# One output projection per attention layer, its inputs kept in device memory, in a two-layer streaming encoder

## What was changed

The attention outputs of the first seven tiles of each layer (actr in float32 and its low part actl in bfloat16, 128 x 1152 each) are stored to device memory by the sync engine ("spill"). When the last projection of the layer has read h, they are loaded back into h and hl, seven of eight blocks ("restore"); the last tile writes its output straight into the eighth block. In the last tile, 56 steps ("P", eight units of seven k-blocks) accumulate the output projection of the seven tiles in PSUM, from the fourth query block on, and each unit is added to the residual once; the eighth tile's part is a tail of eight products after the tile, over two sets of three banks. The step "OUT" is gone from every tile. The k-blocks of the next tile's projections are spread anew: a fifth of them stand ahead of the first scores ("lead"), and where only q is to be projected none stand in the last stream group ("late" 0). The hardware loop of the odd layer is written out.

```diff
@@ -854,44 +854,44 @@
     return P * (CACHE_B[kind] + 1)
 
 
-def tile_steps(kind, fill, out, keys):
-
-
-    outs = [("OUT", n) for n in range(KT)] if out else []
-    steps = [("KT",), ("VT",), ("CQ",)] + outs[0:1] + [("CK",)] + outs[1:2] + [("VS",)] if keys else [("CQ",)] + outs[0:2]
-    last = 0 if kind == "A" else 1
-    body = []
+def tile_steps(kind, fill, last, keys):
+
+
+    lead = 0 if last else 10
+    late = 0 if fill == "q" else 1
+    body = [("KT",), ("VT",), ("CQ",), lead, ("CK",), lead, ("VS",), lead] if keys else [("CQ",), 3 * lead]
+    steps = []
+    pair = 0 if kind == "A" else 1
     for u in range(QB + 1):
 
 
         scored = u < QB
 
-        one, two = ((outs[2:4], outs[4:5]), (outs[5:6], outs[6:8]))[u] if u < 2 and out else ([4], [4])
+        one, two = ([0], [0]) if last and u < 3 else ([4], [4])
         body += [("FA", u - 1)] if u else []
         body += ([("S", u, 0)] if scored else [("QZ", 0)]) + ([("V", u - 2)] if u > 1 else [])
         body += [("KR",)] if u == 0 and keys else []
         turned, finished = [("T", u - 1, 0)] if u else [], [("N", u - 2)] if u > 1 else []
         body += finished + one + turned if kind == "A" else turned + finished + one
         body += ([("S", u, 1)] if scored else []) + ([("O", u - 2)] if u > 1 else [])
-        body += ([("T", u - 1, 1)] if u and last else []) + two
+        body += ([("T", u - 1, 1)] if u and pair else []) + two
     body += [("V", QB - 1)]
     for g in range(2):
-        u = QB + g
-        body += [("K", g, 0), ("K", g, 1), 3, ("N", u - 1), ("SK", g, 0), ("K", g, 2), ("O", u - 1), 2, ("SK", g, 1),
-                 ("K", g, 3), ("SK", g, 2), 1, ("SK", g, 3), ("VH", g, 0), ("VH", g, 1), ("X", u), 9, ("FA", u),
-                 ("VI", g, 0), ("VI", g, 1)] + ([("QZ", 1)] if g == 0 else []) + \
-                [("T", u, 0), 4, ("PV", g, 0), ("VH", g, 2), ("VI", g, 2), ("PV", g, 1), ("VH", g, 3), ("VI", g, 3),
-                 ("PV", g, 2), 1, ("PV", g, 3), ("V", u)]
-    body += [4, ("N", QB + 1), 4, ("O", QB + 1)]
+        u, x = QB + g, late if g else 1
+        body += [("K", g, 0), ("K", g, 1), 3 * x, ("N", u - 1), ("SK", g, 0), ("K", g, 2), ("O", u - 1), 2 * x,
+                 ("SK", g, 1), ("K", g, 3), ("SK", g, 2), x, ("SK", g, 3), ("VH", g, 0), ("VH", g, 1), ("X", u), 9 * x,
+                 ("FA", u), ("VI", g, 0), ("VI", g, 1)] + ([("QZ", 1)] if g == 0 else []) + \
+                [("T", u, 0), 4 * x, ("PV", g, 0), ("VH", g, 2), ("VI", g, 2), ("PV", g, 1), ("VH", g, 3),
+                 ("VI", g, 3), ("PV", g, 2), x, ("PV", g, 3), ("V", u)]
+    body += [4 * late, ("N", QB + 1), 4 * late, ("O", QB + 1)]
     total = sum(s for s in body if isinstance(s, int))
-    todo = [("F", name, k) for name in fill for k in range(KT)]
+    todo = [("P", n, k) for n in range(KT) for k in range(KT - 1)] if last else \
+        [("F", name, k) for name in fill for k in range(KT)]
     seen = sent = 0
     turn, later = [], []
     for s in body:
         if not isinstance(s, int):
             steps.append(s)
-            if s == ("OUT", KT - 1):
-                turn = [("W",)]
             continue
         seen += s
         upto = -(-len(todo) * seen // total)
@@ -900,12 +900,17 @@
             turn, later = later, []
         steps += todo[sent:upto]
         for f in todo[sent:upto]:
-            if f[2] == KT - 1:
+            if unit_ends(f):
                 turn += [("W",)]
-                later += [("R", f[1])] if f[1] != "v" else []
+                later += [("R", f[1])] if f[1] in ("q", "k") else []
         sent = upto
     assert sent == len(todo)
     return steps + turn + later
+
+
+def unit_ends(s):
+
+    return s[0] == "F" and s[2] == KT - 1 or s[0] == "P" and s[2] == KT - 2
 
 
 def first_steps():
@@ -923,8 +928,8 @@
         if n + 1 < len(tiles):
             fill = "qkv" if new_kv(*tiles[n + 1]) else "q"
         out.append((k, T, fill, c))
-        c += len(fill) + (n > 0)
-    return out, c + 1
+        c += len(fill)
+    return out, c + KT + 1
 
 
 AB_CHUNKS = plan("AB")[1]
...
@@ -1014,25 +1021,19 @@
 
         def run(eng, do):
 
-            do_steps(do, "A" if not odd else "C", T0 - 1, first_steps(), cb, 0)
-            if not odd:
-                for n, (kind, T, fill, c) in enumerate(tiles):
-                    do_steps(do, kind, T, tile_steps(kind, fill, n > 0, new_kv(kind, T)), cb + c, 0)
-            else:
-                do_steps(do, "C", T0, tile_steps("C", "qkv", False, True), cb + 3, 0)
-                with eng.Fori(T0 + 1, T0 + 7) as T:
-                    do_steps(do, "C", T, tile_steps("C", "qkv", True, True), cb + 6, 2 * (T - T0 - 1), loop=True)
-                do_steps(do, "C", T0 + 7, tile_steps("C", "", True, True), cb + 30, 0)
-
-        def do_steps(do, kind, T, steps, c, turns, loop=False):
-            if loop:
-                do("LOOP", kind, T, (0,), c, turns)
+            do_steps(do, "A" if not odd else "C", T0 - 1, first_steps(), cb)
+            for kind, T, fill, c in tiles:
+                do_steps(do, kind, T, tile_steps(kind, fill, T == TL, new_kv(kind, T)), cb + c)
+
+        def do_steps(do, kind, T, steps, c):
             for s in steps:
-                do(s[0], kind, T, s, c, turns)
-                if s == ("OUT", KT - 1) or s[0] == "F" and s[2] == KT - 1:
+                do(s[0], kind, T, s, c, 0)
+                if unit_ends(s):
                     c += 1
-            if loop:
-                do("END", kind, T, (0,), c, turns)
+
+        def act_of(T):
+
+            return (h[:, 7, :], hl[:, 7, :]) if T == TL else (actr[:, :], actl[:, :])
 
         def next_tile(kind, T):
 
@@ -1084,9 +1085,12 @@
                 return w_in[:, :, bass.ds(off, P)]
 
             def do(what, kind, T, s, c, turns):
-                if s == ("OUT", 0):
-                    row = (T - 1 - (8 if odd else 0)) * P
-                    ring.load(sp, c, w_out[bass.ds(row, P), :], turns)
+                if what == "P" and s[2] == KT - 2:
+                    ring.load(sp, c, w_out.rearrange("(k p) n -> p k n", p=P)[:, :, s[1] * P:(s[1] + 1) * P], 0,
+                              ("p (k n) -> p k n", dict(k=KT)))
+                    if s[1] == 1:
+                        spill(T - 1)
+                        restore()
                 elif what == "F" and s[2] == KT - 1:
                     nk, nT = next_tile(kind, T)
                     src = w_cols(s[1], nk, nT)
@@ -1101,6 +1105,27 @@
                         sp.dma_start(both[:, :, 1, :], src).then_inc(ring.landed[sl], 16)
                     else:
                         ring.load(sp, c, src, turns, ("p (k n) -> p k n", dict(k=KT)))
+                    if s[1] == "q" and T > T0:
+                        spill(T - 1)
+
+            def spill(T):
+
+                t = T - T0
+                if T == TL - 1:
+                    sp.wait_ge(S.spilled, sb_ + 32 * t)
+                sp.wait_ge(S.act_low, un(T, UNITS - 1))
+                sp.dma_start(G.act_high_dram[t], actr[:, :].bitcast(F32)).then_inc(S.spilled, 16)
+                sp.dma_start(G.act_low_dram[t], actl[:, :]).then_inc(S.spilled, 16)
+
+            def restore():
+
+                ring.done(sp, cb + tiles[-1][3] - 1)
+                for t in range(7):
+                    if t == 6:
+                        sp.wait_ge(S.restored, sb_ + 32 * 6)
+                        sp.wait_ge(S.spilled, sb_ + 32 * 7)
+                    sp.dma_start(h[:, t, :].bitcast(F32), G.act_high_dram[t]).then_inc(S.restored, 16)
+                    sp.dma_start(hl[:, t, :], G.act_low_dram[t]).then_inc(S.restored, 16)
 
             run(sp, do)
             ring.load(sp, cb + total - 1, w_out[7 * P:8 * P, :])
@@ -1277,10 +1302,8 @@
                             else:
                                 pe.wait_ge(S.k_evac, kv(nk, nT) + 1)
                         elif name == "q":
-                            if first:
-                                pe.wait_ge(S.v_rows, n + 1)
-                            else:
-                                pe.wait_ge(S.out_evac, 3 * KT * T)
+                            pe.wait_ge(S.v_rows, n + 1)
+                            pe.wait_ge(S.q_evac, nT)
                         elif name == "k":
                             pe.wait_ge(S.q_evac, nT + 1)
                         else:
@@ -1307,8 +1330,21 @@
                         dst = t_banks[:, t * P:(t + 1) * P] if t < QB else ps[:, 7, 3 * P:4 * P]
                         mm = pe.transpose(dst, F["k"][:, t * P:(t + 1) * P], ident)
                     mm.then_inc(S.k_turned, 1)
-                elif what == "OUT":
-                    out_piece(T - 1, s[1], c, turns)
+                elif what == "P":
+                    j, k = s[1:]
+                    w, wl = ring.ready(pe, c) if k == 0 else (ring.w[c % 2][:, :], ring.wl[c % 2][:, :])
+                    if j == k == 0:
+                        pe.wait_ge(S.v_rows, n + 1)
+                        pe.wait_ge(S.q_evac, T + 1)
```

(115 more changed lines are left out.)

## The program it belongs to

```python
def odd_mixer(h, pos, table, w_in, w_out, cache):
    b, t = h.shape[:2]
    q, k, v = [z.reshape(b, t, C_HEADS, HEAD_DIM) for z in jnp.split(h @ w_in, 3, axis=-1)]
    if cache is None:
        o = band_prompt(q, k, v, table)
    else:
        ...
        o = relbias_core(q, k_all, v_all, table, pos, kpos, None)
    return o @ w_out, (k_new, v_new)

def reference(...):
    ...
    for l in range(DEPTH):
        hp, gp = ada_norm(xp, c_prompt, ada_w[l, 0], ada_b[l, 0], norm_g[l, 0])
        ...
        xp = xp + gp * yp
        xs = xs + gs * ys
        ... # norm, conv_ffn and a second residual
```

## Where the time went without the edit

| | |
|---|---|
| time, median of 3 runs | 4458.58 us (4450.2 to 4459.65) |
| profiled execution | 4433.75 us |
| its span | 4432.2 us |
| granted TensorE clock, mean | 0.902 |
| TensorE busy | 3820.0 us (86%) |
| VectorE busy | 2300.9 us (52%) |
| ScalarE busy | 1365.6 us (31%) |

### One profiled run, no edit

How to read it: one execution, slowest core, us unless ns; L and a number is a source line. 1 busy time by engine, 2 the same in 40 slices (tenths; PEclk the granted TensorE clock), 3 DMA queues, 4 the chain that set the end, 5 groups by cost and what they waited for, 6 DMA issues and landing times. The chain is left out here.

```text
span 4432.2 us, 58538 instructions
## 1 busy us (share of the span) xinstructions
PE 3820.0 (86%) x21708; PEld 2203.2 (50%) x22097; DVE 2300.9 (52%) x3748; ACT 1365.6 (31%) x2652; POOL 467.1 (11%) x997
## 2 busy tenths in 40 slices
PE   6868887887877999999968888888887699999996
PEld 3535455544443555555535555555555455555553
DVE  4554554545546555555454554555544555555554
ACT  5533333333333212122223333333342322222222
POOL 0002122212120000000001111112111000000000
PEclk9887888878768999999989989999996799999998
DMA  7611122201001111111102332223311111111111
GB/s 294 249 47 57 40 63 70 59 25 38 26 21 41 40 43 43 44 39 39 33 24 80 94 99 59 77 78 99 99 44 63 46 44 39 48 39 43 39 39 43
DMA packets 200133, 277.97 MB, mean 63 GB/s; under 512 B 23984, under 2 KB 157721, under 8 KB 199286
## 3 DMA queue, kind: packets, MB, share of 16 engines
q1 hardware_dynamic: 170422, 164.42, 11.4%
q0 software_dynamic: 29504, 110.77, 8.3%
HBM read 250.80 MB, written 51.56 MB: 68 GB/s over the span
## 5 line engine op out<-in xcount | busy, mean ns | idle before, releaser
L95 PE MATMUL psum<-h,ffn_high 128*128 128x512 f32 (+1 forms) x2112 | 1037.3, 531 | 47.2 <-DVE hl L464 47.2
L97 PE MATMUL psum<-hl,ffn_high 128*128 128x512 bf16 (+1 forms) x2028 | 617.1, 337 | 0.0
L99 PE MATMUL psum<-h,ffn_low 128*128 128x512 bf16 (+1 forms) x2066 | 579.5, 332 | 2.9
L95 PE MATMUL psum<-actr,ffn_high 128*128 128x512 f32 (+1 forms) x1056 | 517.0, 530 | 15.7 <-DVE actl L797 15.7
L95 PEld LDWEIGHTS psum<-h,ffn_high 128*128 128x128 f32 x2112 | 409.9, 194 | 133.8 <-issue 44.1
L97 PEld LDWEIGHTS psum<-hl,ffn_high 128*128 128x128 bf16 x2112 | 206.5, 98 | 432.6 <-issue 374.0
L774 DVE TENSOR_SCALAR y<-u,cvT 128x1168 f32<-128x1168 f32 x88 | 78.2, 888 | 530.0 <-ACT u L725 530.0
L95 PE MATMUL psum<-h,attC_high 128*128 128x512 f32 (+1 forms) x576 | 287.0, 538 | 37.1 <-DVE hl L464 23.2
L97 PE MATMUL psum<-actl,ffn_high 128*128 128x512 bf16 (+1 forms) x1012 | 307.9, 337 | 0.0
L99 PE MATMUL psum<-actr,ffn_low 128*128 128x512 bf16 (+1 forms) x1034 | 290.3, 332 | 1.5
L95 PE MATMUL psum<-h,attAB_high 128*128 128x512 f32 (+1 forms) x480 | 261.3, 584 | 31.7 <-DVE hl L464 23.4
(11 more groups left out here) (406 smaller groups left out, 8486.6 us busy)
## 6 DMA issues: line engine op xcount, KB each, us to landing
ada_raw<-in_ada_w SPq DMA_DIRECT2D x48, 1024.0 KB, 8.2
ffn_raw<-in_w_up SPq DMA_DIRECT2D x88, 512.0 KB, 3.9
ffn_raw<-in_w_down SPq DMA_DIRECT2D x44, 512.0 KB, 3.4
raw_C<-in_cache_c_k POOLq DMA_DIRECT2D x64, 256.0 KB, 6.4
raw_C<-in_cache_c_v POOLq DMA_DIRECT2D x64, 256.0 KB, 3.4
out_ck_s<-in_cache_c_k POOLq DMA_DIRECT2D x8, 1984.0 KB, 9.5
out_cv_s<-in_cache_c_v POOLq DMA_DIRECT2D x8, 1984.0 KB, 15.4
attC_raw<-in_w_in_odd SPq DMA_DIRECT2D x24, 512.0 KB, 3.9
```

Source lines behind the costliest of these rows:

```text
L95: return pe.matmul(out, w, x[:, lo:hi], start=first and start, stop=last and stop, skip_group_check=True)
L97: return pe.matmul(out, top(w), xl[:, lo:hi], start=first and start, stop=last and stop, skip_group_check=True)
L99: return pe.matmul(out, wl, top(x[:, lo:hi]), start=first and start, stop=last and stop, skip_group_check=True)
```

## Measured

New time over old: 1.0198, so slower.

The changed kernel takes 4546.95 us (median of 4 runs, 4538.32 to 4548.26), the kernel before 4459.08 us (also 4 runs); the ratio is 1.0198, with a 95% interval of 1.018 to 1.0216. It is slower by about 88 us where 40 us less was forecast. The profiled executions differ by 4536.8 - 4432.2 = 104.6 us. That is more than the medians differ by, since the profiled execution of the kernel before (4433.75 us) is faster than every other one of that kernel on record, the next of which took 4438.88 us. Differences of spans against it come out 10 to 17 us too large.

A forecast was written before the change was run, and what follows sets the result against it. In-order TensorE was taken to set the attention stages' pace, with 75 us waiting for the residual on VectorE. Odd layer -35 and even layer -5 us sum to -40, from 4458.6 to 4418 us, range 4355 to 4475.

The forecast's parts named there:

- The last tiles cost 35 and 55 us more: Last tile of each layer: the moved projection blocks add a net 35 us in the odd layer, 55 us in the even.
- the clock would come back there: Last odd tile: filler brings the granted clock from 0.54 back near 0.90, hiding part of 88 us of work.
- An ordinary odd tile shrinks from 140 to 129 us, seven by 70 us, and the even ones by 60: Seven odd tiles before the last: 6 x 11 + 6 = 70 us less; seven even tiles: 60 us less.
- loads in bulk are inside these figures: Both layers: bulk loads and less filler elsewhere were counted within the layer figures, with no size of their own.
- the 135 us read for the first odd tile: First odd tile, with no projection in it: taken as 2477 - 2342 = 135 us, against 140 us for the six after.
- K-blocks ahead of the first scores bring the tile down further: Start of an ordinary odd tile: with k-blocks ahead of the first scores it was expected to take about 129 us.
- The other side: Both layers: softmax chain limits ordinary tiles' saving to about 70 us, last tiles grow 50 each; about 4490 us; slower 0.21.
- its 6 us a tile: Ordinary tiles, in the case for a slower kernel: they save only the 6 us seen between first and later tiles.

## Afterwards

### Why the prediction was wrong

**The main cause.** The changed kernel is 88 us slower by the medians (4546.95 against 4459.08 us) and 105 us by the profiled executions. The largest avoidable part, 77 us, comes from the order of one queue. The stores of a tile's output stand in the sync engine's queue between the first and the second weight load of the next projections. A store waits for the last output of its tile, up to 132.1 us in the odd layer, and the loads behind it wait with it, although the buffers of the next two were free: in a kernel with the stores moved, the load ahead of the store went out 43 us before it (2723.53 and 2766.94). In the changed kernel the loads land after the tile's start, where ScalarE needs them next in its order: it waited 36.6 + 5.7 us in the even layer and 17.1 us in the odd one, for weights that it never waited for before, and TensorE idled behind it. With nothing changed but the place of the stores, two loads later, those waits were gone, an ordinary odd tile went from 140.8 to 133.1 us, the fourteen ordinary tiles together by 37.5 + 37.5 = 75 us, and the kernel from 4546.95 to 4469.94 us, from 1.98% over the time before to 0.50% (0.35 to 0.65). With the stores and loads left out altogether it took 4462.0 us, so the 12.4 MB out and 12.4 MB back by themselves cost some 8 us. The Trainium skill, in DMA: Bandwidth & Descriptors, section Anatomy of one DMA — SWDGE (gpsimd) path, has a rule that bears on it: a semaphore wait happens on the issuing sequencer before dispatch, and the DMA engines do not wait. The trace agrees for the sync engine's queue: three loads were issued within 8 us, right behind the stores.

The rest is the change itself: the work that it gathers makes the two last tiles 96 us longer, and the ordinary tiles give back 69 us of that once the queue is put right.

Step by step:

- *The last tiles cost 35 and 55 us more.* Right: 37 and 58 us. With 48 of the 56 added blocks left out they fell by 32 and 42 us. Also right was that the clock would come back there: 0.66 to 0.90 in the last odd tile, and the same in the last even one. The clock and gaps that the blocks filled hid about half of 48 x 1.6 = 77 us.
- *An ordinary odd tile shrinks from 140 to 129 us, seven by 70 us, and the even ones by 60.* This is the step that failed. They moved by +1 and +5 us: 75 us were lost by the queue's order, and the rest is the next point. I put the transfers inside a lump ("loads in bulk are inside these figures"), with no term for a wait, and never asked which load stood behind which wait in the queue that issues them. The fault could be seen in the diff: the store is between two loads of a ring that is filled a tile ahead.
- *The rest of the same step was twice too large.* With the queue put right, the ordinary tiles save 36.5 us in the odd layer and 32.4 us in the even one, of 70 and 60 foretold; an odd tile takes 133.1 us, not 129. The forecast of 129 us was worked out from no row: it lay 6 us under the 135 us read for the first odd tile, which has no projection in it, and the k-blocks ahead of the scores were to bring that. The 135 was itself misread. It ran to the first residual update, at 2477.4, which stands 2.6 us inside the second tile; from the cast of q at 2343.4 to the next at 2474.8 the first tile took 131.4 us, and the six after it 140.7 on average. So 9 us a tile were there to be had, 56 us in six, and not 6 us or 11. Of the 56, the six tiles gave 40, and the first took 3 more than before (134.7 us). What took the place of the rest: TensorE's waits in the seven ordinary odd tiles before the change,

```profile
PE psum L85 <- DVE xT L1782: 34.1, 24, 2.1
PE psum L85 <- DVE kcl_C L1678: 21.1, 36, 1.1
PE psum L85 <- ACT E_C L1584: 15.0, 24, 1.8
```

and with the change and the stores later:

```profile
PE psum L85 <- ACT E_C L1610: 44.8, 41, 1.7
PE psum L85 <- DVE kcl_C L1699: 31.7, 42, 1.0
```

The 34.1 us for the residual are gone, but the waits for ScalarE's exponentials rose from 15.0 to 44.8 us and those for the low part of the cached keys and values (kcl) from 21.1 to 31.7: the pieces had been filler for the softmax chain. With eight blocks of nine matmuls whose products are not used put where the pieces had stood in each tile, and no k-blocks ahead of the scores, the two waits were 8.2 and 20.9 us. And the granted clock, 0.93 in an ordinary tile before, was 0.87, so that 72 fewer matmuls a tile (12.7 us at full clock) shortened TensorE's busy time only from 120.7 to 113.1 us.

- *K-blocks ahead of the first scores bring the tile down further.* They bring nothing: with the stores later, the kernel takes 4469.9 us with them and 4473.1 us without, ratios 1.005 and 1.0046. In the queue's faulty order they cost 35 us: 4546.95 with and 4511.94 without. Why they cost there was not found.
- *The other side: the ordinary tiles stay bound by the softmax chain and save only about 70 us over both layers, while the last two grow by 50 each; 4490 us.* This was close to the truth for the change proper: with the stores later the ordinary tiles save 69 us and the last two grow by 95.6, and the kernel is 0.5% slower than before. It was given a small chance, its 6 us a tile was the misreading above, and it too lacked the wait for weights.

So the sum is: +96 us in the two last tiles, -69 us in the ordinary ones from the change proper, and +75 us from the place of the stores, with 2 to 3 us elsewhere: 105 us between the profiled spans. The first two alone are 96 - 69 = +27 us, and by the medians the kernel with its queue put right is 21 us over the one before (4469.94 against 4448.75 us, ratio 1.005), so the idea loses here even then.

How the late weights come to cost 75 us is known in part. At the start of the odd layer's fourth tile ScalarE's wait is 2.8 us, and the first exponential comes 5.1 us later after the copy of v than with the stores moved (18.1 and 13.0 us); the other 2.3 us fall while the clock is low, 0.66 against 1.00 over ten microseconds. The seven ordinary odd tiles lose 37.5 / 7 = 5.4 us each. But the wait does not always cost this. Without k-blocks ahead of the scores, moving the stores gained 39 us in place of 77, and in the profiled executions nothing in the odd layer. And with the eight unused blocks a tile added to that kernel, its stores in the faulty order, ScalarE still waited 38.2 + 22.9 us for weights, yet the seven ordinary odd tiles took 935 us, no more than the 939 of the kernel with the stores moved. How much of the 75 us is idle time and how much is clock was not separated further.

### What to carry to other kernels

A queue that issues prefetches ahead of time must hold nothing that waits for the present: put a store that waits for a result behind the loads that are already free to go, and look in the diff for the order of waits in a queue before pricing the bytes. Work taken out from under a latency chain returned here in part as waits of the chain and as a lower clock; price it by the tile's wait rows and not by the matmul's duration. Filler gathered in one place was paid there, at about half its duration.

### What was not expected of the hardware

A stage of fixed work took about 5% longer at a lower granted clock. The first odd tile has the same steps in four kernels (before, and three without k-blocks ahead of the scores); VectorE is busy for 57.2 to 57.6 us of it in each. Where no weight came late it took 131.4 us at a clock of 0.87 (before) and 137.6 at 0.83 (stores moved). Where the next tile's weights came 2.8 us late, it took 133.1 at 0.87 (with unused blocks of matmuls in the later tiles) and 140.0 at 0.82 (without them). Each figure is of one execution, and what set the clock was not found.

Matmuls whose products are not used cost nothing here: with 864 of them, at the start of twelve tiles, the clock of the ordinary odd tiles that hold them was between 0.87 and 0.93, against 0.80 to 0.87 in the same tiles without, and the kernel was 28 us faster, with the k-blocks standing later too. Whether the unused blocks or the later k-blocks gave the 28 us was not told apart, and 6.9 us of it lie in a tile that holds none of them.

The Trainium skill, in TensorE: Matmul & The Clock Gate, section HAM oscillation, describes kernels in which waits between bursts of matmuls bring the clock to half, so that the next burst starts slow. This case's trace agrees in part: behind 3.37 us of idle time a tile's first k-block ran at the lower of the two levels, its wide float32 matmuls at 0.99 us where later ones took 0.60, and with the stores moved and 1.25 us of idle time it ran at the higher one. But the clock was at 0.66 in the ten microseconds ahead of that wait too, so the wait did not bring it down there.
